# Fox attention: late rough scores spread over heads 0 to 3, first queries loaded ahead of keys and values

## What was changed

Of the rough scores in the last block of the key and value stage, those of the block before it stand 1.5 quarter steps apart and not 2, so they end earlier. The 8 late rough scores stand at groups 2 and 4 of fox heads 0 to 3 and not at groups 2 to 5 of heads 0 and 1. SyncE issues the four query loads of head 0 before the first load of keys and values and not behind it; the query loads of head 1 come after the stores of keys of heads 0 to 3; the remaining tiles of keys and values of head 0 and the keys of head 1 come before the last key stores (heads 4 to 7) and not behind them; two waits ahead of these are narrower or gone.

```diff
--- before.py
+++ after.py
@@ -580,7 +580,7 @@
         for n, (h, t) in enumerate((h, t) for h in range(H) for t in range(TB)):
             after = LATE if b == 1 else b + 1
             if after < NB:
-                STEPS[after * CHUNKS * QUARTERS + (2 if b == 1 else 1) + 2 * n].append(("X", h, BLOCKS[b] * TB + t))
+                STEPS[after * CHUNKS * QUARTERS + (2 if b == 1 else 1) + (2 * n if after < NB - 1 else 3 * n // 2)].append(("X", h, BLOCKS[b] * TB + t))
             elif h < H // 2:
                 STEPS[LAST + 1 - H + n].append(("X", h, BLOCKS[b] * TB + t))
     LATE_X = [(h, BLOCKS[-1] * TB + t) for h in range(H // 2, H) for t in range(TB)]
@@ -780,10 +780,8 @@
             for h in range(2, H):
                 if n == (FIRST_QUARTER + (h - 2) * HEAD_QUARTERS + AT["S"][-1]) // QUARTERS + 1:
                     load_head(h)
+        fox["second_loads"](sp)
         store_k(NB - 1, 1)
-        for i in range(2):
-            sp.wait_ge(k_out[i], 64 * NB)
-            sp.wait_ge(v_out[i], 32 * NB)
 
     def gpsimd(pool):
         own["gpsimd"](pool)
@@ -1313,7 +1311,7 @@
     FIRST, LAST = TB, TB - 1
     PER_HEAD = len(GROUPS)
     NG = H * PER_HEAD
-    LATE_AT = [(h, q) for h in range(2) for q in range(2, PER_HEAD)]
+    LATE_AT = [(h, q) for h in range(H // 2) for q in (2, 4)]
     assert len(LATE_AT) == kv["LATE_X"]
     r1 = Carve(R1)
     late_values, late_keys = r1.cut(NT, 4 * HD), r1.cut(S)
@@ -1387,26 +1385,27 @@
 
     def first_loads(sp):
 
+        kv["window_done"](sp)
+        load_queries(sp, 0, slice(0, 1), q_in[0])
         kv["values_done"](sp)
         kv["keys_stored"](sp, 0, NB - 1)
         load_keys(sp, 0, 0)
         kv["values_stored"](sp, NB - 1)
         kv["block_done"](sp, NB - 1)
         load_values(sp, 0, 0)
-        kv["window_done"](sp)
-        load_queries(sp, 0, slice(0, 1), q_in[0])
+
+    def second_loads(sp):
+
         load_queries(sp, 1, slice(0, 1), q_in[1])
+        kv["keys_stored"](sp, 0, NB)
+        load_keys(sp, 0, 1)
+        kv["values_stored"](sp, NB)
+        load_values(sp, 0, 1)
         load_keys(sp, 1, 0)
 
     def sync(sp):
-        for e in range(2):
-            kv["keys_stored"](sp, e, NB)
-        kv["values_stored"](sp, NB)
-        load_keys(sp, 0, 1)
-        load_values(sp, 0, 1)
         load_keys(sp, 1, 1)
-        kv["key_banks_read"](sp)
-        kv["value_banks_read"](sp)
+        kv["keys_stored"](sp, 1, NB)
         kv["block_done"](sp, NB)
         for odd in range(2):
             load_queries(sp, odd, slice(1, H // 2), q_in[2])
@@ -1620,7 +1619,7 @@
             if g >= LAG:
                 weigh(g - LAG)
 
-    return {"sync": sync, "gpsimd": gpsimd, "scalar": scalar, "vector": vector, "tensor": tensor, "first_loads": first_loads,
+    return {"sync": sync, "gpsimd": gpsimd, "scalar": scalar, "vector": vector, "tensor": tensor, "first_loads": first_loads, "second_loads": second_loads,
             "first_made": first_made, "first_tops": first_tops, "first_shift": first_shift,
             "keys_read": lambda engine, h: engine.wait_ge(scored, 2 * PER_HEAD * (h + 1)),
             "values_read": lambda engine, h: engine.wait_ge(weighted, PER_HEAD * (h + 1)),
```

## The computation

```python
SEQ, D_MODEL, HEAD_DIM, FOX_HEADS = 2048, 1024, 64, 8

def fox_mixer(q, k, v, log_f):
    F = jnp.cumsum(log_f.astype(jnp.float32), axis=1)
    ...
    def block(args):
        qi, Fi, i = args
        s = jnp.einsum("bqhd,bkhd->bhqk", qi, k).astype(jnp.float32) * (d ** -0.5)
        s = s + (Fi[..., :, None] - Fk[..., None, :])
        qpos = i * FOX_BLOCK + jnp.arange(FOX_BLOCK)
        s = jnp.where(kpos[None, :] <= qpos[:, None], s, -jnp.inf)
        p = jax.nn.softmax(s, axis=-1)
        return jnp.einsum("bhqk,bkhd->bqhd", p.astype(v.dtype), v)
    ...

def reference(x, ...):
    h = rmsnorm(x, pre_attn_g[l])
    proj = h @ w_in[l]
    out_a = swa_sink_mixer(...)        # 8 heads, window of 128, 2 KV heads
    out_b = fox_mixer(...)             # 8 heads, causal over all 2048 keys
    mix = jnp.concatenate([out_a, out_b], axis=-1) @ w_out[l]
    x = x + rmsnorm(mix, post_attn_g[l])
    h = rmsnorm(x, pre_ffn_g[l])
    y = conv_ffn(h, w_up[l], conv_w[l], conv_b[l], w_down[l])
    return x + rmsnorm(y, post_ffn_g[l])
```

## Baseline

| | us |
|---|---|
| median of 3 runs (lowest to highest) | 662.98 (662.46 to 675.0) |
| profiled execution, device time | 657.82 |
| span of its slowest core, core 7 | 656.2 |
| spans of the 8 cores | 651.6 to 656.2 |
| TensorE busy (page, part 1) | 604.1 (92%) |
| VectorE busy | 442.7 (67%) |
| ScalarE busy | 298.3 (45%) |
| DMA, mean over the span | 165 GB/s |

### Profiler output for the unedited kernel

The page is one execution under the profiler, slowest core; times in us unless marked ns, Lnnn a source line. Parts: engine busy times, 40 slices in busy tenths (PEclk is TensorE's granted clock), DMA queues, the critical chain, the costliest instruction groups (busy, mean ns, idle before and its releaser), DMA issues.

```text
span 656.2 us, 15242 instructions; the slowest of 8 cores (651.6 to 656.2 us)
## 1 busy us (share of the span) xinstructions
PE 604.1 (92%) x4858; PEld 589.1 (90%) x4858; DVE 442.7 (67%) x867; ACT 298.3 (45%) x552; POOL 45.0 (7%) x114
## 2 busy tenths in 40 slices
PE   0999899999999999986889999998999999999991
PEld 0798799999999999986789999998999999999990
DVE  1887346645757668656557888568897777777754
ACT  3773023323241332211445768284776655566533
POOL 1000211012021200004000000000000000000000
PEclk9999899999999999998979999999999999999997
DMA  7979564555645552229899772272367555555302
GB/s 189 302 209 204 133 205 130 157 160 157 191 138 153 148 153 62 68 92 230 208 262 293 240 231 79 74 233 75 115 181 244 180 171 179 187 189 186 110 1 64
DMA packets 64277, 108.01 MB, mean 165 GB/s; under 512 B 5928, under 2 KB 44744, under 8 KB 62664
## 3 DMA queue, kind: packets, MB, share of 16 engines
q1 hardware_dynamic: 63624, 105.99, 55.1%
q10 hardware_dynamic: 576, 1.05, 0.7%
HBM read 86.67 MB, written 20.35 MB: 163 GB/s over the span
## 4 chain that ended last, share of the span: by engine, by line
PE 81%; DVE 5%; issue 4%; SPq 4%; DMA 3%; ACT 3%; DVEq 0%; ACTq 0%
PE kv_v L1145 13%; PE mlp_units L151 5%; PE mlp_units L150 5%; PE mlp_units L149 5%; PE kv_k L149 4%; PE mlp_y L150 4%; PE kv_k L151 4%; PE kv_k L150 4%; PE mlp_y L149 4%; PE mlp_y L151 4%; PE fox_o L149 2%; PE kv_steps L149 2%; PE fox_o L151 2%; PE fox_o L150 2%; PE kv_steps L150 2%
## 5 line engine op out<-in xcount | busy, mean ns | idle before, releaser
L1145 PE MATMUL kv_v<-all_parts,attention_x_parts 128*128 128x256 f32 (+1 forms) x768 | 106.9, 290 | 3.4 <-DVE all_first_parts L1002 2.0
L1145 PEld LDWEIGHTS kv_v<-all_parts,attention_x_parts 128*128 128x128 f32 x768 | 97.9, 191 | 4.3 <-issue 3.9
L1814 ACT ACTIVATE all_parts<-all_raw 128x1024 fp32r<-128x1024 f32 x56 | 59.3, 1062 | 36.1 <-PE mlp_units L151 17.6
L149 PE MATMUL kv_k<-attention_x_parts,all_parts 128*128 128x256 f32 x256 | 75.0, 293 | 0.0
L151 PE MATMUL kv_k<-attention_x_parts,all_parts 128*128 128x256 f32 x256 | 71.7, 280 | 0.0
L150 PE MATMUL kv_k<-attention_x_parts,all_parts 128*128 128x256 f32 x256 | 71.7, 280 | 0.0
L1890 DVE TENSOR_TENSOR all_parts<-all_raw,all_parts 128x1024 fp32r<-128x1024 f32 x56 | 68.3, 1219 | 0.8 <-ACT all_parts L1814 0.6
L1461 ACT ACTIVATE fox_prob<-fox_scores,attention_negF 128x260 f32<-128x260 f32 (+1 forms) x128 | 48.5, 422 | 42.4 <-PE fox_scores L1589 38.9
L1085 DVE SCALAR_TENSOR_TENSOR attention_fox_top<-kv_steps,kv_negF,attention_fox_top 128x260 f32<-128x260 f32 (+1 forms) x112 | 45.0, 406 | 24.6 <-PE kv_steps L1243 20.5
L149 PE MATMUL mlp_units<-mlp_h_hi,all_parts 128*128 128x260 f32 x192 | 54.1, 282 | 0.9 <-DVE mlp_h_lo L1924 0.9
L151 PE MATMUL mlp_units<-mlp_h_hi,all_parts 128*128 128x260 f32 x192 | 54.3, 283 | 0.0
(11 more groups left out here) (289 smaller groups left out, 1718.4 us busy)
## 6 DMA issues: line engine op xcount, KB each, us to landing
all_raw<-w_a SPq DMA_DIRECT2D x22, 512.0 KB, 5.4
all_raw<-w_g SPq DMA_DIRECT2D x22, 512.0 KB, 5.2
all_raw<-w_down SPq DMA_DIRECT2D x22, 512.0 KB, 4.2
v_parts<-all_first_parts SPq DMA_DIRECT2D x32, 256.0 KB, 2.6
all_parts<-k_parts SPq DMA_DIRECT2D x8, 896.0 KB, 6.7
all_raw<-xT SPq DMA_DIRECT2D x6, 1024.0 KB, 6.6
all_raw<-x_rows SPq DMA_DIRECT2D x6, 1024.0 KB, 7.1
all_raw<-w_own SPq DMA_DIRECT2D x8, 512.0 KB, 11.2
```

What stands on the lines that cost most here:

```text
L149: nc.tensor.matmul(out, w_hi, x_hi, start=start, stop=False)
L1145: i = nc.tensor.matmul(ps_v[:, e, 0:cols.stop - cols.start], x[:, b % 2, k, t * P:(t + 1) * P], w[:, k, cols], start=first, stop=last)
L1814: nc.scalar.activation(w_hi[n % PARTS], raw[:, n % RAWS], ACT.Copy).then_inc(w_hi_done, 1)
```

## Expected

From 290 to 345 us the handover (SyncE's serial queue, late rough scores) was taken as the bound, not TensorE. Terms 1.5 + 4 - 1.5 + 0.5 = 4.5 us, about 3.5 taken, gave 659.5 us, range 655.5 to 663.5.

## Timing with the edit

New time over old: 0.9929, so faster.

| | before | after |
|---|---|---|
| median, us (21 runs each, side by side) | 662.03 | 657.23 |
| lowest run, us | 658.17 | 654.42 |
| profiled execution, device time, us | 657.82 | 657.69 |
| spans of the 8 cores, us | 651.6 to 656.2, mean 654.1 | 646.6 to 656.1, mean 651.8 |

The ratio is 0.9929, 95% interval 0.9913 to 0.9945: 4.7 us less. The two profiled executions end together on their slowest core (core 7 in both); the cores' mean shows a gain of 2.3 us.

A forecast was written before the change was run, and what follows sets the result against it.

The forecast's parts named there:

- the stalls on the maxima: TensorE, 290 to 345 us: late scores at groups 2 and 4 remove about 4 of 5.3 us in four stalls.
- the wait of up to 4.0 us for the queries of head 0: TensorE at the handover: loading queries first removes this 3.9 us wait, but most of it is not on the path.
- the term of the loads: Handover, low part of group 2: last key stores land at 316 to 318 us; gain 1.5 us, less a colder clock.
- the bad case I had named: Last key stores land at 320 us or later, TensorE returns at half clock, late scores stall in four heads: 665 us.
- the clock: TensorE's dips at 305 to 310 and 335 to 340 us may go or move: 0.5 us gained.
- the denser rough scores of the last block: End of the key blocks: they free VectorE ahead of the same wait and gain nothing.
- what the four heads pay back: Heads 1 to 3: a reciprocal in front of the maximum costs 0.5 us each, 1.5 us put back.

## Looking back

### Why the prediction was right in its time and wrong in three of its terms

I forecast 659.5 us (655.5 to 663.5), about 3.5 us less. The kernel took 657.23 us against 662.03, 0.9929 of the time before (0.9913 to 0.9945), 4.7 us less.

**The main cause, stated outright.** The 8 late rough scores were moved from four neighbouring groups of heads 0 and 1 to every second group of heads 0 to 3. With this one line changed alone the kernel took 654.61 us against 663.43, ratio 0.9888 (0.9842 to 0.9933), by the ratio 7.4 us less, more than the whole change brings. At the old places TensorE waited in four stalls, 6.1 us in all (mean of the cores), until VectorE had taken the maximum of the late score before; at the new ones none of these waits is left. The rest of the change takes part of this away.

**Right: the stalls on the maxima are on the path.** I counted 4 us of 5.3 us as gone. With the late scores moved alone all of them go (6.1 us, mean of the cores), but all waits together shrink only from 9.3 to 4.3 us, since TensorE now reaches others. In the whole change 3.1 us of these stalls remain, nearly all of it one wait of up to 4.6 us a core in head 0: in VectorE's order the maximum at group 2 stands behind a low part that waits for the last key stores.

**Right: the wait of up to 4.0 us for the queries of head 0 was mostly not on the path.** With the queries alone loaded first, TensorE no longer waited for them and the kernel took 664.28 us against 662.09 (ratio 1.0039, 1.0020 to 1.0057). I had named the landing of the last key stores as the gate behind this wait; nearer ones came first. The mean wait of 2.9 us for the queries gave way to 1.8 us of the first late score, which waits until VectorE has read the column maxima of head 1 from the same bank, and 0.9 us for the first exponential. The four stalls on the maxima stayed, at 5.0 us. The time rises by 0.4%; a colder clock (0.818 against 0.857 in the 40 us from 305 to 345 us) is part of that, the rest stays open.

**Wrong: the term of the loads.** I put down a gain of 1.5 us at the handover. I had the order of the stores right (they now stand behind 896 KB of head 1's keys). Their landing I had too early: 316 to 318 us, read off core 7, where the low part that waits for them starts at 320.4 us, which is the bad case I had named (the mean of the cores is 317.5 us, against 313.6 before). And I had its price wrong. I reckoned that TensorE comes to the gate with more work done; but it idled there and then ran at half clock. In the changed kernel's one profiled execution the first low part of head 2 starts 34.5 to 35.0 us after the last copy of keys on the three cores that wait at most 2.1 us for maxima, and 37.2 to 39.3 us on the five that wait 3.4 to 4.6 us. The whole change with the old pitch of the rough scores took 0.9931 of the time before; with the late scores moved and the queries first, but every other load and store in its old order, it was 0.9868 (0.9843 to 0.9893). So the new order costs 4.2 us, give or take some 2 us. With the late scores at their old places the new loads and stores made the kernel slower, 1.0081 (1.0048 to 1.0114).

**Mis-sized: the clock.** I counted 0.5 us. In the 40 us from 305 to 345 us the granted clock, mean of the cores, is 0.857 before and 0.938 with the late scores alone: 0.081 x 40 = 3.2 us of matmul work at full speed, an estimate, and beside 5.0 us less of waiting. Over the whole span of the timed runs it is 0.978 and 0.984. In the whole change it is 0.835, slightly worse than before: the dip at 335 to 340 us went, and one at 320 to 330 us, where 10 us hold 41 matmuls, came with the new idle time. In the traces shown here each stretch at 0.50 between 305 and 345 us, TensorE's 1.2 GHz level, comes behind waits of TensorE (not every wait has one behind it). The Trainium skill, TensorE: Matmul & The Clock Gate, section "What's actually happening", says that "the default state is throttled, and activity releases the throttle"; the traces agree, in that the clock fell after idle time and was back at 1.00 after work.

**Right: the denser rough scores of the last block bring nothing.** With their old pitch put back the changed kernel took 0.9931 of the time before, against 0.9929.

**Wrong: what the four heads pay back.** I put back 1.5 us, because in heads 1 to 3 a reciprocal stands before the maximum on VectorE. No such stall came: behind head 0 a late score of the changed kernel waits at most 0.3 us for a maximum. Heads 2 and 3 do take 24.8 us instead of 23.8 us (mean of the cores), but that is the work of the four late scores that moved there, some 0.34 us of matmul each, and heads 0 and 1 are rid of it.

The sum came out close by luck. For the late scores I had 4 - 1.5 + 0.5 = 3 us, and they brought 7.4 us alone; for the loads I had a gain of 1.5 us, and their new order costs some 4 us. Two errors of some 4 to 6 us each cancelled.

**What was not settled.** In the changed kernel, issuing the last stores ahead of the second loads brought the low part of group 2 forward by 7.0 us and left the time at 0.9937 (0.9916 to 0.9958), since TensorE then waited up to 4.7 us a core for the keys of head 1. There the two cores that waited 0.9 us or less had head 2 under way 7 to 9 us before the four that waited 3.2 to 4.7 us. So it is shown that the new order of stores and loads costs some 4 us, but not that the late stores alone do; the differences between cores say that either late transfer can set the pace; which order of the whole burst would be best was not tried.

### What to carry to other kernels

When a side task hands one buffer back and forth between two engines, place its steps so far apart that the second engine's answer falls into slack; the price of too close a spacing is the stall and the slow clock behind it, here 5.0 us of waiting net and an estimated 3 us of clock, of which 7.4 us showed in the time. A wait that another wait covers is worth nothing: before removing one, look for the next thing that the same engine would wait for, here the bank that VectorE had still to read, and the maxima behind it. In a queue that is issued in order, moving one transfer forward makes another one last; name that one, and its reader, before counting a gain. A single traced execution can be a quick or a late one of its kernel: set it beside the timed runs before reading a difference of 2 us from it.

### What the runs showed of the hardware

The landing of a store depends on what was issued ahead of it. The last four key stores of 128 KB each took 5.0 to 6.2 us from issue to landing (medians of the pairs, all cores) right behind the 896 KB key load in the changed kernel, and 2.4 to 3.1 us with the stores issued ahead of it. The Trainium skill, DMA: Bandwidth & Descriptors, section "Queues, rings and completion order", says that the semaphore's increment lands only after every earlier write of that DMA engine; these numbers agree, though they cannot tell that rule from mere queueing behind the load's bytes. The key load itself took 6.0 to 6.8 us in the changed kernel and 6.2 to 10.4 us with the stores ahead. The stores in front do not explain that: on cores 0 and 3 it took 6.2 and 6.6 us behind the same stores. What does was not found.

The issue of one small transfer held SyncE for about 0.6 us (two in 1.2 us in most lines of the timelines), and two took 4 to 6 us more than that where they were the next ones behind the 896 KB value loads: 7.08 us for two at 295.90 us before, 5.29 us for two at 300.52 us after (core 7).

The clock's cost does not show as a wait. On core 7, 40 us hold 30.8 us of busy TensorE before and 34.3 us with the late scores alone, 3.5 us more, and yet 271 matmuls against 214; the busy time of the page hides the difference, the count beside it shows it.
